# Layer 1's indexer and attention products alternate between two halves of the TensorE array

**Trace summary.** How to read it: one execution, slowest core, us unless ns; L and a number is a source line. 1 busy time by engine, 2 the same in 40 slices (tenths; PEclk the granted TensorE clock), 3 DMA queues, 4 the chain that set the end, 5 groups by cost and what they waited for, 6 DMA issues and landing times.

```text
span 1772.3 us, 21621 instructions
## 1 busy us (share of the span) xinstructions
PE 1661.9 (94%) x7992; PEld 1277.8 (72%) x7992; DVE 1211.9 (68%) x1543; ACT 839.2 (47%) x875; POOL 134.0 (8%) x215
## 2 busy tenths in 40 slices
PE   5999999699999899878979999999999999999994
PEld 4664745399999656653757888888888888888883
DVE  1598543444444369983338899788887888788883
ACT  2014520233332231452226776776767676776761
POOL 3001101000000001635200000000000000000000
PEclk9999699899999999989979999999999999999997
DMA  8420312755552222552146999999999999999991
GB/s 291 143 96 14 90 60 60 249 164 169 166 167 102 96 74 80 148 150 62 34 166 232 332 398 320 325 340 360 367 315 335 321 389 320 328 357 337 378 316 55
DMA packets 174468, 385.81 MB, mean 218 GB/s; under 512 B 29574, under 2 KB 78855, under 8 KB 174234
## 3 DMA queue, kind: packets, MB, share of 16 engines
q1 hardware_dynamic: 166674, 367.78, 59.1%
q0 software_dynamic: 7696, 16.69, 3.3%
HBM read 377.55 MB, written 7.19 MB: 217 GB/s over the span
## 4 chain that ended last, share of the span: by engine, by line
PE 85%; SPq 4%; DVE 4%; ACT 3%; issue 2%; DMA 1%; POOL 1%; POOLq 0%; ACTq 0%; DVEq 0%
PE psum L1379 78%; SPq L734 3%; PE psum L2107 1%; ACT arena L946 1%; DVE parts L2884 1%; PE psum L1588 1%; DMA arena<-state_conv_b 1%; SPq L729 1%; SPq L731 1%; PE psum L1542 1%; PE psum L1387 0%; PE psum L1580 0%; DVE arena L2928 0%; ACT parts L1306 0%; ACT zone L1227 0%
## 5 line engine op out<-in xcount | busy, mean ns | idle before, releaser
L1379 PE MATMUL psum<-parts 128*128 128x512 f32 (+2 forms) x5076 | 1034.4, 365 | 20.0 <-DVE parts L2487 8.4
L1379 PEld LDWEIGHTS psum<-parts 128*128 128x128 f32 x5076 | 867.6, 188 | 174.3 <-issue 17.2
L2884 DVE TENSOR_TENSOR parts<-arena,parts 128x2048 fp32r<-128x2048 f32 (+1 forms) x280 | 603.9, 2168 | 107.2 <-ACT parts L1306 106.0
L1306 ACT ACTIVATE parts<-arena 128x2048 fp32r<-128x2048 f32 (+1 forms) x280 | 509.7, 1822 | 219.6 <-PE psum L1379 207.7
L1379 PE MATMUL psum<-arena 128*128 128x320 f32 (+13 forms) x1264 | 315.8, 410 | 7.5 <-DVE zone L2685 2.8
L1379 PEld LDWEIGHTS psum<-arena 128*128 128x128 f32 (+3 forms) x1264 | 198.5, 187 | 114.9 <-issue 60.2
L1379 PE MATMUL psum<-arena,zone 128*128 128x512 f32 (+7 forms) x510 | 147.9, 507 | 2.2 <-ACT arena L946 1.4
L1379 PEld LDWEIGHTS psum<-arena,zone 128*128 128x128 f32 (+4 forms) x510 | 69.9, 180 | 67.6 <-issue 60.6
L1117 ACT ACTIVATE parts<-arena 128x1024 fp32r<-128x1024 f32 x66 | 67.4, 1057 | 98.8 <-PE psum L1379 98.8
L946 ACT ACTIVATE arena<-psum 128x512 f32<-128x512 f32 (+6 forms) x108 | 59.4, 590 | 95.7 <-PE psum L1975 33.2
L2487 DVE TENSOR_TENSOR parts<-arena,parts 128x1024 fp32r<-128x1024 f32 x66 | 78.6, 1223 | 22.2 <-ACT parts L1117 22.2
(11 more groups left out here) (387 smaller groups left out, 929.6 us busy)
## 6 DMA issues: line engine op xcount, KB each, us to landing
arena<-o_we_down SPq DMA_DIRECT2D x88, 1024.0 KB, 5.5
arena<-o_we_gate SPq DMA_DIRECT2D x64, 1024.0 KB, 6.2
arena<-o_we_up SPq DMA_DIRECT2D x64, 1024.0 KB, 5.6
arena<-o_we_gate SPq DMA_DIRECT2D x32, 768.0 KB, 4.3
arena<-o_we_up SPq DMA_DIRECT2D x32, 768.0 KB, 4.4
arena<-e_w_in SPq DMA_DIRECT2D x7, 2048.0 KB, 18.5
arena<-e_w_gate SPq DMA_DIRECT2D x11, 1024.0 KB, 5.5
arena<-e_w_up SPq DMA_DIRECT2D x11, 1024.0 KB, 8.0
```

Source lines behind the costliest of these rows:

```text
L1306: act.activation(hi_piece(i, words), raw_piece(i, words), ACT.Copy).then_inc(behind("piece_hi"), 1)
L1379: return pe.matmul(dst, w, m, start=start, stop=stop)
L2884: dve.tensor_tensor(lo_piece(i, words), raw_piece(i, words), hi_piece(i, words).bitcast(F32), ALU.subtract).then_inc(behind("piece_lo"), 1)
```

**Timings so far.**

| what | value |
|---|---|
| time, median of 3 runs | 1779.2 us (1777.1 to 1780.04) |
| span of the profiled execution | 1772.3 us |
| TensorE matmul (PE) busy | 1661.9 us, 94% |
| TensorE weight load (PEld) busy | 1277.8 us, 72% |
| VectorE (DVE) busy | 1211.9 us, 68% |
| ScalarE (ACT) busy | 839.2 us, 47% |
| GpSimd (POOL) busy | 134.0 us, 8% |
| HBM traffic over the span | 217 GB/s |
| chain that ended last, by engine | PE 85%, SP's queue 4%, DVE 4%, ACT 3% |

**Computes.**

```python
def indexer_scores(qi, wi, ki):                    # 4 indexer heads of 64, one shared key
    dots = jnp.einsum('bthd,bsd->bhts', qi, ki).astype(F32)
    return jnp.einsum('bhts,bth->bts', jax.nn.relu(dots), wi.astype(F32))

def sparse_attend(q, k_sel, v_sel, valid):         # 8 query heads, 2 key heads of 64
    ...
    s = jnp.einsum('btgrd,btkgd->btgrk', qg, k_sel).astype(F32) * (HEAD_DIM ** -0.5)
    s = jnp.where(valid[:, :, None, None, :], s, NEG)
    pr = jax.nn.softmax(s, axis=-1).astype(v_sel.dtype)
    o = jnp.einsum('btgrk,btkgd->btgrd', pr, v_sel)
    return o.reshape(b, t, N_HEADS * HEAD_DIM)
...
sc = indexer_scores(qi, wi, ki_all)                # causal mask, then
_, idx = lax.top_k(sc, topk)                       # 64 keys (prompt) or 256 keys (samples) are kept
```

**Modification.** Only TensorE's program is touched. The order of the products changes in four places; which products are made, their shapes and their operands' sizes stay. In the indexer's prompt products, heads 2 and 3 now use the copy of query and key on partitions 64 to 127.

```diff
-                for h in range(4):
-                    ins = mm(bank(3 + 2 * i + h // 2)[:, 256 * (h % 2):256 * (h % 2) + 256], qiT[0:64, h, P * i:P * i + P],
-                             kkT[0:64, 1, 0:SEQ], True, True)
+                for h in (0, 2, 1, 3):
+                    half = slice(64 * (h // 2), 64 * (h // 2) + 64)
+                    ins = mm(bank(3 + 2 * i + h // 2)[:, 256 * (h % 2):256 * (h % 2) + 256], qiT[half, h, P * i:P * i + P],
+                             kkT[half, 1, 0:SEQ], True, True)
...
-                for b in (2 * q, 2 * q + 1):
-                    r0 = 64 * (b % 2)
-                    for c in range(4):
-                        if n and b % 2 == 0 and c % 2 == 0:
-                            pe.wait_ge(sem("s_kept"), 2 * n - 1 + c // 2)
+                pair = [(b, 64 * (b % 2)) for b in (2 * q, 2 * q + 1)]
+                for c in range(4):
+                    if n and c % 2 == 0:
+                        pe.wait_ge(sem("s_kept"), 2 * n - 1 + c // 2)
+                    for b, r0 in pair:
                         mm(bank(c)[r0:r0 + 64, :], q_blk[:, b, :], k_T[b][:, 512 * c:512 * c + 512], True, True)
+                for b, r0 in pair:
                     ins = mm(bank(7)[r0:r0 + 64, 0:NT], q_blk[:, b, :], kkT[:, 0, SEQ + NT * b:SEQ + NT * b + NT], True, True)
                 ins.then_inc(sem("scores_mm"), 1)
 
             def scores_prompt(i):
 
-                for h in range(8):
-                    if i and h % 4 == 0:
-                        pe.wait_ge(sem("s_kept"), 1 + h // 4)
+                if i:
+                    pe.wait_ge(sem("s_kept"), 2)
+                for h in (0, 4, 1, 5, 2, 6, 3, 7):
                     g, r = h // 4, h % 4
...
-                for h in range(8):
-                    g, r = h // 4, h % 4
+                for r in range(4):
                     for kc in range(2):
-                        ins = mm(bank(6)[64 * g:64 * g + 64, r * P:(r + 1) * P], v_tok[:, kc, 64 * g:64 * g + 64],
-                                 probs_pT[:, h, kc, :], kc == 0, kc == 1)
+                        for g in range(2):
+                            ins = mm(bank(6)[64 * g:64 * g + 64, r * P:(r + 1) * P], v_tok[:, kc, 64 * g:64 * g + 64],
+                                     probs_pT[:, 4 * g + r, kc, :], kc == 0, kc == 1)
                 ins.then_inc(sem("pv_p_mm"), 1)
```

**Estimate beforehand.** An engine-changing chain (TensorE, ScalarE, VectorE, key-page transfers) was taken to set the end, with TensorE-bound experts behind it. 7.4 + 0.3 + 2 = 9.7 us, some 0.5 us left to new waits, gave 1770 us, range 1766 to 1775.

**Effect.** The edit saved 0.57% of the run time.

The changed kernel takes 1767.02 us (median of 7 runs, 1764.62 to 1775.56) against 1779.2 us (7 runs). The ratio is 0.9943, with a 95% interval of 0.9927 to 0.9958, so the change makes the kernel 10.1 us faster (7.5 to 13.0). The profiled execution's span is 1765.4 us.

The account below looks back on a forecast made before the run.

Parts of the forecast that it names:

- Two halves nearly double the rate, 3.1 us off a pair of samples, 1.2 us off a value product.: Alternating halves save 1.2 us at the second value product, 3.1 us each at scores(1) and scores(0), 7.4 us together.
- scores(3) gains only some 0.3 us, for ScalarE's scaling needs a reciprocal that VectorE reaches late.: After scores(3), scaling needs VectorE's reciprocal at 784.30 us, fixed by earlier selection rounds, leaving only about 0.3 us to gain.
- What scores_prompt(1) and the first value product gain is hidden behind ScalarE's scaling.: Behind the key-page wait, ScalarE's scaling hides scores_prompt(1) and the first value product; they add nothing to the sum.
- What scores(2) gains is hidden, since the key pages' transfer ends that wait at 758.3 us.: The gain of scores(2) goes into the wait for key pages ending at 758.3 us; it adds nothing to the sum.
- The indexer's products give 2 us, because the page transfers start earlier.: The prompt's indexer products, 5.36 us at clock 0.69, get 2 us shorter, which moves the key pages' transfers forward.
- The experts hand on what the attention gains.: Behind the attention's chain the experts are bound by TensorE, so what the chain gains should reach the end.

**Why the prediction was right on the time, and where its sum was wrong.**

The time was forecast as 1770 us (1766 to 1775), from a sum of 9.7 us of which 0.5 us was left to new waits; 1767.02 us was measured, 10.1 us faster by the ratio (7.5 to 13.0). The main cause is the one that was named: float32 products that use half of the array's rows or columns run at the same time on both halves once the queue offers them in turn, and in the last three groups of layer 1's attention (the second value product, scores(1), scores(0)) nothing else ends the wait. There the chain shrank from 9.12 + 6.33 us to 5.51 + 3.74 us, 6.2 us, with the experts behind it as long as before (960.91 and 961.03 us from the mask to the end). With these three groups alone alternating, the kernel was 4.8 us faster (0.9 to 8.7). But two other terms of the sum were wrong and made up for each other. That the sum came out so near is partly luck.

- *Two halves nearly double the rate, 3.1 us off a pair of samples, 1.2 us off a value product.* Right in kind, a little off in size. A pair's scores went from 6.35 to 3.7 us, 2.6 to 2.7 us less, a factor of 1.7, and the value product from 3.35 to 1.98 us, 1.4 us less. On the path that makes 6.2 us where 7.4 us were forecast. The term took the old order for one without overlap, but it had some: the first product of a pair's second sample began beside the last of the first sample (at 805.49 us, while that one's two instructions began at 805.48 and 805.91 us), so a pair needed fourteen steps of 0.43 us and now needs eight. The new order on a single half of the array left the indexer's products at 5.36 us, so it is the halves and not the order of banks. The Trainium skill's page "TensorEngine Tiling (Array Packing)" says under Key Properties that different tiles can load weights and multiply in parallel; this case's trace agrees, with 3.72 us instead of 6.35 for the same twenty instructions.
- *scores(3) gains only some 0.3 us, for ScalarE's scaling needs a reciprocal that VectorE reaches late.* Right. Between scores(3) and the turning of the probabilities 11.62 us became 11.45 us, and TensorE's wait there grew from 5.27 to 7.72 us. VectorE has three selection rounds between the two, so the reciprocal comes 7.85 us after the start of scores(3) before the change and 7.86 us after it; it is fixed to that start and not to a point in time. The Trainium skill's page "TensorEngine Tiling (Array Packing)" warns under PSUM Bottleneck that faster products don't speed up the copies out of PSUM; here, too, ScalarE's 1.84 us of copies behind the last scores stayed in the chain.
- *What scores_prompt(1) and the first value product gain is hidden behind ScalarE's scaling.* Right that it is hidden: from the start of scores_prompt(1) to scores(3) it was 11.23 or 11.24 us in seven of the eight kernels profiled, three with the new order there and four with the old one (12.42 us in the changed kernel, where a stretch at half clock from 767 to 771 us lies in it). The scaling, 3.29 us, hides only the first of the two. The value product runs beside VectorE's two steps over the prompt's scores, 4.6 us together, for which scores(3) waited 0.76 us before and 2.14 us after.
- *What scores(2) gains is hidden, since the key pages' transfer ends that wait at 758.3 us.* This step failed. With scores(2), scores(3), both scores_prompt and the first value product alone alternating, the kernel was 3.9 us faster (1.6 to 6.2). The step took one execution's wait for a fixed time. The pages came 108 to 109 us after the sum of the indexer's heads in seven of the eight kernels profiled, and where the indexer ran at full clock, that sum was early: the pages were there 7.0 to 7.4 us after the start of scores(2) in four kernels, not the 8.9 to 9.4 us of the three where it ran at half clock. scores(2) itself ran at half clock there, behind a longer idle stretch. In the old order it then took 9.3 us and ended the wait itself; alternating it took 5.1 to 6.7 us and was done before the pages. In four of the five executions with the indexer at full clock the chain that ended last goes through scores(2) and not through the transfers. The way from scores(2) to scores_prompt(1) was 12.5 to 13.1 us in the four kernels with the new order and 15.0 to 16.3 us in the four without.
- *The indexer's products give 2 us, because the page transfers start earlier.* This term was mis-sized: the traces show about 0.4 us. Of the 5.36 us that it was taken from, about two thirds ran at half clock. At full clock the sum of the indexer's heads comes 0.9 us earlier (10.00 against 10.86 us after the first of its products), and the pages 0.5 to 1.0 us. scores(2) waits for VectorE's selection, which the first half of the indexer's products releases, 0.84 us earlier (1.16 against 2.00 us at full clock); what came of that at the mask was 0.4 us (164.93 against 165.29 us after the first of the indexer's products, with all the other groups alternating in both). The times allow it and more: with these products put back alone, the rest of the change was still 10.7 us faster than before (7.3 to 14.0), and by themselves they gave 1.8 us (-1.2 to 4.8).
- *The experts hand on what the attention gains.* Right; every kernel had 961.0 to 961.1 us behind the mask but the before (960.91) and two with longer stretches at half clock (963.14 and 969.95).

What stays open: how much of the 3.9 us of scores(2) and its four fellow groups hangs on the clock in the indexer's stretch. The old order of the indexer had full clock there in 2 of 5 profiled executions and half clock in 3; the new order had full clock in 3 of 3. But the code ahead of that point was the same in all of them, and the three with half clock are those that reached the indexer's first product soonest (636.14, 636.31 and 636.91 us), the five with full clock those that reached it later (637.04 to 638.89 us), with either order. That speaks for something ahead of the change as its cause and against the new order; only 0.13 us lie between the nearest two, and what moved that start isn't shown. No kernel with scores(2) in the new order was profiled with half clock there, so whether the five groups gain anything then isn't shown either.

**What to carry to other kernels.**

If products use only half of the array's rows or columns, let the halves take turns in the queue: blocks of two or four instructions overlapped fully here, blocks of ten only at their ends. Count the gain only at the groups whose end something waits for, and look for the engine that ends each other wait. But a wait that ended on a transfer by only 2 or 3 us in one profile is no fixed bound: half-clock stretches lay on different groups in different executions. A shorter group can then still pay, as scores(2) did; that this was so in every timed run isn't shown.

**What the runs showed of the hardware.**

Two products on different halves of the columns can start out of the queue's order. In the kernel before, scores(1)'s first instruction of 512 columns, for the lower half, began at 795.26 us, ahead of the last three instructions of the value product (795.37 us and later), which use the upper half and stand before it in the queue. On one half the starts keep their distance: 0.43 us at 512 columns, 0.22 us at 256 and 0.11 us at 128, all at full clock, and alternating products start in pairs at these same distances. At half clock the distance at 256 columns was 0.43 us.

The clock fell to half in short stretches, and not at the same place in every execution: the old order of the indexer had it from 638 to 645 us in the kernel before and not at all there in two other kernels with the same code up to that point. With TensorE idle for about 2.1 us before scores(2), the clock stayed at 1.00 there (three kernels profiled); with 4.7 to 5.7 us of idle time before it, it was at 0.50 during scores(2) (five kernels). These five are also the ones with the indexer at full clock, so the runs don't part the two. In the old order about two thirds of the indexer's 5.35 us were such a stretch (from 638.0 us on). A later one made the profiled execution with only the second value product, scores(1) and scores(0) alternating 9 us longer than it would have been (116 instructions in 31.12 us at clock 0.52 for the most part, against 22.10 us), more than the groups had gained. So a profile of one execution gives the lengths of the groups well, and the sum less so; here the table cut at common instructions was what made eight profiles comparable.
